# A two-layer transformer trunk: new slot tables for routing, attention's second tile and the rows on VectorE, and the last phase's residual at row 32

## The chip, the cores and the metric

One core of one Trainium2 chip runs the kernel. The metric is the device time of one execution in microseconds (us); the kernel before takes 1504.36 us (median of 3 runs, 1503.44 to 1504.91).

## The reference, cut to what matters

The input `x` is 256 rows (two tiles of 128) of 1024 float32. There are two layers: layer 0 mixes tokens by sliding-window attention (16 heads, 4 key/value heads), layer 1 by HGRN2, a gated linear recurrence of 8 heads. Each is followed by a PEER expert layer, which is where the time goes:

```python
def block(xb):                                   # 128 tokens
    q = (xb @ w_q).reshape(PEER_BLOCK, PEER_HEADS, 2, PEER_HALF)
    s = jnp.einsum('phcd,hckd->phck', q, keys_f)
    sv, si = lax.top_k(s, PEER_TOPK)
    cand = sv[:, :, 0, :, None] + sv[:, :, 1, None, :]
    cv, ci = lax.top_k(cand.reshape(PEER_BLOCK, PEER_HEADS, 256), PEER_TOPK)
...
    expert = i1 * PEER_N_KEYS + i2               # 8 heads x 16 experts of 16384
    gates = jax.nn.softmax(cv, axis=-1)
    u = u_tab[expert]
    act = jax.nn.gelu(jnp.einsum('pd,phkd->phk', xb, u), approximate=False)
    return jnp.einsum('phk,phkd->pd', gates * act, v_tab[expert])
```

Each token picks 128 experts a layer, and each expert is a row `u` and a row `v` of 1024 float32. `h` is the residual stream; the output is its last RMS norm.

## The kernel before

**Slots.** The expert layers are four phases of `PER = 128` slots: phase 0 is layer 0 on tile 0, phase 1 layer 0 on tile 1, phases 2 and 3 layer 1 on tiles 0 and 1. In a slot GpSimd issues one indirect DMA that gathers, for each of the 128 tokens, 8 KB (`u` and `v` of one expert) into one of the `RING = 8` places of `ring`. This is 1.05 MB a slot, 512 slots in all. VectorE then multiplies `u` with the token's row and sums (L1067, "dots"); ScalarE makes gelu and the coefficient, and for TensorE a diagonal matrix (L540, `diag`); TensorE adds the row into PSUM `acc` with two matmuls of `diag` against the 1024 columns of `v` (L1474). A few slots, those in the table `VECTOR_ROWS`, are "rows on VectorE": it adds `coef * v` straight to `h` (L1078), after the dots of the slot behind. Gather n+8 is issued (L520) when row n is added, because it goes to the same place of the ring.

**What stands beside the slots.** Every engine runs one fixed program. After slot q's own work (`foreground`) comes `beside(p, q)`: pieces of the work for the next phase. In phase 0 that is attention on tile 1 (four head groups, the first at `ATTN_HEAD`, the next each `ATTN_PERIOD` slots later), in phases 1 and 2 HGRN (four pairs of heads at slots 8, 28, 48, 68: projection in the first 14 slots, then seven levels, one a slot, each a matmul pair on TensorE (L1363) and four operations on VectorE (L892, L876, L884, L885)). And in every phase it is the routing of the phase's own later heads: unit 0 and 1 are the first two heads, done at the end of the phase before; units 2, 3 and 4 are pairs of heads, done in the slots that `SECOND`, `THIRD` and `FOURTH` name. A `Pair` has the slots of its 32 projection matmuls on TensorE (L1425), of a copy on ScalarE, of the scores on TensorE (L1447), and of eleven pieces on VectorE: four times a top 16 (L933 to L937, `top`), then candidates, two halves of a top 16 of 256, compare, pick, choose (which gives the gathers their indices) and gates.

**Between phases.** At slot 1 of a phase VectorE adds `acc` to `h` (L793, `add_up`), which needs every row of the phase before; TensorE's first row of the phase waits for it (`h_ready`). In phase 3 TensorE then puts `h` of tile 1 into `acc` (L1471), so that the last rows are added onto the residual and the final norm reads `acc` alone. Rows that VectorE adds to `h` later than that would be lost, and phase 3 has none.

**Weights.** SyncE issues the loads of the mixers' and of routing's weights in the program's order, each behind its semaphore waits; it is not held to the slots. `load_route(1, pair)` loads 2.3 MB.

## Time and profile before

| | before |
|---|---|
| runs | 1503.44, 1504.36, 1504.91 us, median 1504.36 |
| the profiled execution | 1506.12 us, its span 1504.2 us |
| moved by DMA | 607.65 MB, mean 404 GB/s |
| TensorE | busy 1336.1 us (89%) |
| VectorE | busy 1097.2 us (73%) |
| ScalarE, GpSimd | busy 658.8 and 591.1 us |
| granted TensorE clock | mean 0.983 |

The profile names engines PE (TensorE), PEld (its weight loads), DVE (VectorE), ACT (ScalarE), POOL (GpSimd) and SP (SyncE). "Released by" or "waited for" is the instruction whose semaphore ended a wait. A window of the trace is given in us from the start of the span.

### The profile page before, as it was taken

Reading aid. Unit: us, or ns where it says so; the run is one execution under the profiler, and the core shown is the slowest. Engines: PE = TensorE matmul, PEld = TensorE weight load, DVE = VectorE, ACT = ScalarE, POOL = GpSimd, SP = SyncE. Lnnn points to the kernel's source line nnn. Section 1 sums busy time; section 2 is a strip of 40 time slices with the busy share of each in tenths; the row PEclk is TensorE's granted clock in tenths of the full one; section 3 lists DMA queues with packets and bytes.
Section 4 is the critical chain, followed back from the end, with each engine's and each line's share of the span. In section 5 each row is a group of like instructions: output and inputs, shape, how many; then the busy total and the mean of one; then the engine's idle time right before and its main releaser. Section 6 shows DMA issues by size and latency. Waiting matters only on the chain.

```text
span 1504.2 us, 15769 instructions
## 1 busy us (share of the span) xinstructions
PE 1336.1 (89%) x4880; PEld 732.9 (49%) x4880; DVE 1097.2 (73%) x2595; ACT 658.8 (44%) x1888; POOL 591.1 (39%) x521
## 2 busy tenths in 40 slices
PE   8999988888999889897899998999899988977787
PEld 5655544433566566463356656656445633422222
DVE  3567997955869879676587887978858696584444
ACT  3325454453454453433455445353445444343334
POOL 0044554443434443243443434334344345344442
PEclk9999999999999999999999999999999999999999
DMA  9599999999999999999999999999999999999997
GB/s 368 209 367 378 383 421 421 422 421 421 422 421 420 421 421 420 422 421 420 421 396 396 397 421 421 421 422 420 418 405 421 367 408 420 422 421 421 422 421 299
DMA packets 83972, 607.65 MB, mean 404 GB/s; under 512 B 9969, under 2 KB 10673, under 8 KB 12081
## 3 DMA queue, kind: packets, MB, share of 16 engines
q0 software_dynamic: 74016, 536.90, 86.9%
q1 hardware_dynamic: 9152, 69.24, 11.2%
q8 instruction: 38, 0.62, 0.2%
q10 hardware_dynamic: 720, 0.52, 0.1%
q14 instruction: 46, 0.37, 0.1%
HBM read 605.57 MB, written 1.05 MB: 403 GB/s over the span
## 4 chain that ended last, share of the span: by engine, by line
DMA 37%; PE 35%; DVE 18%; ACT 6%; issue 3%; POOL 0%; DVEq 0%; POOLq 0%
DMA ring<-experts,idx 36%; PE acc L1474 20%; DVE ring L1067 9%; PE rbank L1425 2%; PE ab L1347 2%; PE ab L1350 2%; ACT diag L540 1%; PE acc L1203 1%; PE y L1214 1%; PE cbank L1425 1%; ACT L654 1%; ACT coef L540 1%; DMA ring<-attn_in 1%; ACT gel L654 1%; DVE si L934 1%
## 5 line engine op out<-in xcount | busy, mean ns | idle before, releaser
L1474 PE MATMUL acc<-ring,diag 128*128 128x512 f32 x1924 | 936.0, 614 | 155.5 <-ACT diag L540 152.0
L520 POOL DMA_INDIRECT ring<-experts,idx x510 | 584.8, 1147 | 835.4 <-PE acc L1474 743.3
L1067 DVE CUSTOM_DVE_ANT_0 ring<-ring,xn 128x1024 f32<-128x1024 f32 x512 | 625.0, 1223 | 266.7 <-DMA ring<-experts,idx 257.4
L1474 PEld LDWEIGHTS acc<-ring,diag 128*128 128x128 f32 x1924 | 339.8, 192 | 555.3 <-ACT diag L540 294.0
L654 ACT ACTIVATE gel<-dots 128x1 f32<-128x1 f32 x512 | 103.6, 202 | 729.9 <-DVE dots L1067 729.0
L540 ACT ACTIVATE diag<-ident,coef 128x128 f32<-128x128 f32 x481 | 193.3, 402 | 15.7
L540 ACT ACTIVATE coef<-gate,gel 128x1 f32<-128x1 f32 x512 | 150.9, 295 | 16.6
L1425 PEld LDWEIGHTS rbank<-xTs,wroute 128*128 128x128 f32 x640 | 89.8, 197 | 44.7 <-issue 44.1
L1425 PE MATMUL rbank<-xTs,wroute 128*128 128x128 f32 x640 | 91.0, 280 | 0.0
L1347 PEld LDWEIGHTS ab<-xTs,wmix 128*128 128x128 f32 x512 | 67.5, 193 | 16.3 <-issue 15.4
L1347 PE MATMUL ab<-xTs,wmix 128*128 128x128 f32 x512 | 69.8, 276 | 0.0
L1350 PE MATMUL ab<-wmix,xTs 128*128 128x256 f32 x256 | 68.1, 380 | 0.0
L654 ACT ACT_TABLE_LOAD x47 | 60.3, 1283 | 0.8
L1350 PEld LDWEIGHTS ab<-wmix,xTs 128*128 128x128 f32 x256 | 44.4, 191 | 13.1 <-issue 10.5
L1067 DVE DVE_READ_ACCUMULATOR2_ANT dots<- 128x1 f32 x512 | 42.1, 82 | 0.0
L1078 DVE SCALAR_TENSOR_TENSOR h<-ring,coef,h 128x1024 f32<-128x1024 f32 x31 | 39.7, 1281 | 1.2 <-ACT coef L540 1.2
L1425 PEld LDWEIGHTS cbank<-xTs,wroute 128*128 128x128 f32 x256 | 32.0, 192 | 10.0 <-issue 10.0
L1403 PE MATMUL y<-wmix,xn 128*128 128x512 f32 x64 | 35.7, 642 | 0.0
L876 DVE TENSOR_TENSOR mix<-mix 128x512 f32<-128x512 f32 x48 | 33.2, 692 | 1.6
L1425 PE MATMUL cbank<-xTs,wroute 128*128 128x128 f32 x256 | 32.3, 275 | 0.0
L1363 PEld LDWEIGHTS cbank<-mix 128*128 128x128 f32 x128 | 19.6, 195 | 15.7 <-issue 15.2
L649 ACT ACT_TABLE_LOAD x20 | 25.7, 1283 | 0.4
(265 smaller groups left out, 1016.0 us busy)
## 6 DMA issues: line engine op xcount, KB each, us to landing
wmix<-hgrn_in SPq DMA_DIRECT2D x29, 1024.0 KB
wroute<-route_w SPq DMA_DIRECT2D x8, 2304.0 KB, 20.3
ring<-experts,idx POOLq DMA_INDIRECT x510
wmix<-hgrn_out SPq DMA_DIRECT2D x7, 1024.0 KB
ring<-attn_in SPq DMA_DIRECT2D x3, 1536.0 KB, 8.5
wmix<-attn_out SPq DMA_DIRECT2D x4, 1024.0 KB, 10.7
ring<-attn_in SPq DMA_DIRECT2D x2, 768.0 KB, 8.3
h<-x SPq DMA_DIRECT2D x2, 512.0 KB, 6.7
```

The lines of the kernel that those rows point to most:

```text
L520: pool.indirect_dma_start(out=ring[:, k * 2 * D:(k + 1) * 2 * D], out_offset=None, in_=experts, in_offset=bass.IndirectOffsetOnAxis(ap=idx ...
L540: return act.activation(to, of, ACT.Copy, scale=scale)
L649: act.activation(ge[:, hs], cvs[:, hs], ACT.Exp, scale=rroute[:, tile:tile + 1]).then_inc(g_exp, 1)
L654: link(act.activation(gel[:, k:k + 1], dots[:, k:k + 1], ACT.Gelu))
L876: dve.tensor_tensor(to, hkq, sufpre, ALU.mult).then_inc(h_factors, 1)
L1067: dve.tensor_tensor_reduce(out=u_rows(k), in0=u_rows(k), in1=xn[:, tile], scale=1.0, scalar=0.0, op0=ALU.mult, op1=ALU.add, accum_out=dots ...
L1078: dve.scalar_tensor_tensor(h[:, tile], v_rows(k), coef[:, c:c + 1], h[:, tile], ALU.mult, ALU.add).then_inc(v_added, 1)
L1347: last = nc.tensor.matmul(ab[:, j, c * P:(c + 1) * P], w[:, k, c * P:(c + 1) * P], xTs[:, 0, key], start=first, stop=end, skip_group_check ...
L1350: last = nc.tensor.matmul(ab[:, j, 2 * P:4 * P], xTs[:, 0, key], w[:, k, 2 * P:4 * P], start=first, stop=end, skip_group_check=True)
L1403: last = nc.tensor.matmul(y[:, j * HALF:(j + 1) * HALF], h_oT(tile)[:, c], wmix[:, UNIT_HOMES, c * D + j * HALF:c * D + (j + 1) * HALF], s ...
L1425: last = nc.tensor.matmul(bank_of(u, c), weights_of(u)[:, (k * RHC + c) * P:(k * RHC + c + 1) * P], xTs[:, 1, k], start=k == 0, stop=k == ...
L1474: last = nc.tensor.matmul(acc[:, j * HALF:(j + 1) * HALF], diag[:, m % DIAGS], v_rows(k)[:, j * HALF:(j + 1) * HALF], start=n % PER == 0 a ...
```

## The change

Tables of slots change, and with them where pieces stand:

- Attention's first group on tile 1 begins 8 slots later (2 for -6) with a period of 21 for 23, so that the last ends where it did (r = 36 for 38 at the output projection).
- `SECOND`, `THIRD` and `FOURTH` have three entries: phase 0, phases 1 and 2 together, phase 3. In phases 1 to 3 the projection of unit 3 leaves slots 0 to 7 (for 22 to 27, in phase 3 for 11 to 25), uses bank `rbank` as the others do, and its VectorE pieces go from slots 17 to 36 to slots 32 to 55. Unit 4 goes from 34 to 62 to 45 to 82.
- Rows on VectorE: 18 a phase in phases 0 to 2 (before 11, 10 and 10), and 7 in phase 3 (before none). Most of the new ones stand in slots 1 to 21 and at 123 and 126; in phases 1 and 2 none stands between 21 and 55.
- The residual of phase 3 is put into `acc` at slot 32, when all rows of VectorE are in `h`.
- SyncE issues `load_route(1, 1)` behind the unit loads of phase 1, so that three route loads follow each other.

```diff
-ATTN_HEAD = -6
-ATTN_PERIOD = 23
+ATTN_HEAD = 2
+ATTN_PERIOD = 21
...
-THIRD = (Pair(spread((19, 31)), 31, 32, (33,) + spread((36, 42), (43, 46)) + (47,), 43),
-         Pair(spread((0, 5), (7, 8)), 10, 11, spread((17, 23), (32, 37)), 33))
+THIRD = (Pair(spread((20, 31)), 31, 32, spread((33, 39), (42, 45), (46, 48)), 43),
+         Pair(spread((22, 28)), 28, 29, spread((32, 36)) + (37,) + spread((39, 43), (54, 56)), 44),
+         Pair(spread((11, 26)), 26, 27, tuple(range(28, 49, 2)), 41))
...
-    return (SECOND, THIRD, FOURTH)[unit - 2][min(p, 1)]
-
-
-VECTOR_ROWS = ((26, 28, 30, 49, 51, 53, 55, 59, 61, 63, 66),
-               (36, 38, 39, 40, 41, 72, 74, 76, 79, 81), (36, 38, 39, 40, 41, 72, 74, 76, 79, 81), ())
+    return (SECOND, THIRD, FOURTH)[unit - 2][(p + 1) // 2]
+
+
+HGRN_ROWS = (1, 5, 11, 13, 15, 17, 19, 21, 55, 56, 57, 75, 77, 93, 94, 96, 123, 126)
+VECTOR_ROWS = ((1, 8, 11, 12, 27, 29, 38, 49, 53, 55, 57, 59, 63, 65, 66, 85, 123, 126), HGRN_ROWS, HGRN_ROWS,
+               (1, 4, 6, 8, 10, 12, 14))
...
-                    elif p == 1 and q == 60:
+                    elif p == 1 and q == 104:
                         load_route(1, 1)
...
-                if n == 3 * PER:
+                if n == 3 * PER + RESIDUAL:
+                    pe.wait_ge(v_added, vector_rows(PHASES * PER))
                     for j in range(2):
                         nc.tensor.matmul(acc[:, j * HALF:(j + 1) * HALF], ident[:], h[:, 1, j * HALF:(j + 1) * HALF],
-                                         start=True, stop=True, skip_group_check=True)
+                                         start=False, stop=True, skip_group_check=True)
                 for j in range(2):
                     last = nc.tensor.matmul(acc[:, j * HALF:(j + 1) * HALF], diag[:, m % DIAGS], v_rows(k)[:, j * HALF:(j + 1) * HALF],
-                                            start=n % PER == 0 and p < 3, stop=True, skip_group_check=True)
+                                            start=n % PER == 0, stop=True, skip_group_check=True)
```

TensorE at the start of phase 0, before: `acc<-ring,diag` x2 is one expert row, `ab<-xTs,wroute` the projection of unit 1, `rbank<-xTs,wroute` that of unit 2, and the transposes into `ab` (L1210) belong to attention's first group.

```order
59 L1474 MATMUL acc<-ring,diag 128x512 x2
60 L1425 MATMUL ab<-xTs,wroute 128x128 x8
61 L1474 MATMUL acc<-ring,diag 128x512 x2
62 L1425 MATMUL ab<-xTs,wroute 128x128 x8
63 L1474 MATMUL acc<-ring,diag 128x512 x2
64 L1447 MATMUL ab<-wroute,rqT 128x128 x2
65 L1474 MATMUL acc<-ring,diag 128x512 x4
66 L1425 MATMUL rbank<-xTs,wroute 128x128 x4
67 L1210 MATMUL ab<-ident,xTs 128x128 x3
```

The same place after the change.

```order
59 L1475 MATMUL acc<-ring,diag 128x512 x2
60 L1425 MATMUL ab<-xTs,wroute 128x128 x16
61 L1475 MATMUL acc<-ring,diag 128x512 x2
62 L1447 MATMUL ab<-wroute,rqT 128x128 x2
63 L1475 MATMUL acc<-ring,diag 128x512 x2
64 L1425 MATMUL rbank<-xTs,wroute 128x128 x4
65 L1475 MATMUL acc<-ring,diag 128x512 x2
```

Row 1 is gone from TensorE, so one row less stands ahead of unit 1's scores, and the transposes have left this place.

TensorE at the start of phase 3, before: L1471 is the residual, `cbank<-xTs,wroute` is unit 3's projection, L1447 the scores of unit 2, and L1417 the broadcast of the final norm's gain.

```order
864 L1425 MATMUL cbank<-xTs,wroute 128x128 x5
865 L1471 MATMUL acc<-h,ident 128x512 x2
866 L1474 MATMUL acc<-ring,diag 128x512 x2
867 L1425 MATMUL cbank<-xTs,wroute 128x128 x5
868 L1447 MATMUL rbank<-wroute,rqT 128x128 x4
869 L1474 MATMUL acc<-ring,diag 128x512 x2
870 L1425 MATMUL cbank<-xTs,wroute 128x128 x6
871 L1417 MATMUL y<-gain_rows,ident 128x128 x8
872 L1474 MATMUL acc<-ring,diag 128x512 x2
873 L1425 MATMUL cbank<-xTs,wroute 128x128 x5
```

The same place after the change.

```order
821 L1425 MATMUL rbank<-xTs,wroute 128x128 x8
822 L1475 MATMUL acc<-ring,diag 128x512 x4
823 L1447 MATMUL rbank<-wroute,rqT 128x128 x4
824 L1417 MATMUL y<-gain_rows,ident 128x128 x8
825 L1475 MATMUL acc<-ring,diag 128x512 x10
826 L1425 MATMUL rbank<-xTs,wroute 128x128 x2
```

The residual and unit 3's projection have left; between the phase's first row and the gain's broadcast stand only the four matmuls of the scores. What has come in their place is on VectorE, at the same point of the program (after `add_up`, L793):

```order
1907 L793 TENSOR_TENSOR h<-h,acc 128x1024
1908 L1067 ISA ring,dots<-ring,xn 128x1024
1909 L1067 ISA dots 128x1
1910 L1078 SCALAR_TENSOR_TENSOR h<-ring,coef,h 128x1024
1911 L1067 ISA ring,dots<-ring,xn 128x1024
1912 L1067 ISA dots 128x1
1913 L774 TENSOR_SCALAR ms<-ss 128x1
1914 L775 RECIPROCAL ims<-ms 128x1
1915 L933 MAX sv<-rbank 128x8
```

Before, the two dots operations stood here without the L1078 between them.

## Rows read from the trace of the kernel before

**Rows 1.** The profile's page: GB/s that DMA moved in 40 equal slices.

```profile
GB/s 368 209 367 378 383 421 421 422 421 421 422 421 420 421 421 420 422 421 420 421 396 396 397 421 421 421 422 420 418 405 421 367 408 420 422 421 421 422 421 299
```

**Rows 2.** Busy time by window; the last column is GB/s.

```profile
0.00:80.00 80.00, 73.57 (x318) 45.32 (x319) 36.57 (x121) 25.81 (x76) 6.12 (x11) 1.00 0.74 291
80.00:180.00 100.00, 92.38 (x390) 55.50 (x389) 75.96 (x198) 42.98 (x126) 43.89 (x37) 0.98 0.97 374
...
760.00:860.00 100.00, 96.48 (x428) 60.23 (x427) 83.03 (x229) 50.13 (x133) 39.62 (x36) 1.00 0.99 393
...
1080.00:1100.00 20.00, 18.28 (x52) 8.61 (x52) 16.64 (x33) 11.78 (x35) 12.01 (x9) 1.00 0.97 388
...
1160.00:1220.00 60.00, 57.20 (x244) 34.46 (x244) 47.82 (x120) 31.03 (x81) 25.00 (x22) 1.00 0.96 379
...
1480.00:1504.20 24.20, 15.88 (x34) 5.58 (x32) 10.46 (x20) 10.98 (x32) 3.87 (x3) 0.98 0.57 232
```

**Rows 3.** Waits over the whole span: us in total, times, longest.

```profile
POOL ring L520 <- PE acc L1474: 743.3, 424, 7.6
```

**Rows 4.** VectorE in order of time, phase 0, slots 2 to 15.

```profile
88.67 0.49 DVE L805 TENSOR_TENSOR xTs<-mix 128x320 f32<-128x320 f32 x1 [2.73 <-PE cbank L1203]
...
97.84 0.30 DVE L933 MAX8 sv<-ab 128x8 f32<-128x128 f32 x1 [6.94 <-PE ab L1447]
...
121.85 0.56 DVE L857 SCALAR_TENSOR_TENSOR xn<-ab,mix 128x384 f32<-128x384 f32 x1 [4.46 <-PE cbank L1298]
131.57 0.30 DVE L933 MAX8 sv<-rbank 128x8 f32<-128x128 f32 x1 [2.67 <-PE rbank L1447]
```

**Rows 5.** TensorE in order of time, phase 0: row 0, a projection, row 1.

```profile
88.47 1.88 PE L1474 MATMUL acc<-ring,diag 128*128 128x512 f32 x4
90.19 1.95 PE L1425 MATMUL ab<-xTs,wroute 128*128 128x128 f32 x16
91.97 1.88 PE L1474 MATMUL acc<-ring,diag 128*128 128x512 f32 x4
```

**Rows 6.** One line's instructions: shortest, median and longest in ns.

```profile
L1078 DVE SCALAR_TENSOR_TENSOR h<-ring,coef,h x31: 1270/1280/1302, 165.4 to 1055.3; 128x1024 f32<-128x1024 f32 x31
...
L991 DVE TENSOR_TENSOR picks<-picks,sif x19: 691/1219/1222, 110.5 to 1332.8; 128x1024 f32<-128x1024 f32 x12, 128x512 f32<-128x512 f32 x7
...
L520 POOL DMA_INDIRECT ring<-experts,idx x510: 935/940/3091, 73.0 to 1475.9; - x170
```

**Rows 7.** Two windows of L1067 (two records a slot), the second again with all engines.

```profile
111.20:173.50 62.30, 29.06 (x48) 1.00 0.96 366
...
878.90:975.90 97.00, 39.40 (x64) 0.98 1.01 421
...
878.90:975.90 97.00, 89.78 (x411) 59.37 (x412) 83.11 (x186) 39.45 (x116) 37.19 (x32) 0.98 1.01 421
```

**Rows 8.** VectorE in order of time, the start of phase 3, its waits.

```profile
1179.66 1.22 DVE L793 TENSOR_TENSOR h<-h,acc 128x1024 f32<-128x1024 f32 x1 [2.79 <-PE acc L1474]
...
1186.75 0.30 DVE L933 MAX8 sv<-rbank 128x8 f32<-128x128 f32 x1 [2.30 <-PE rbank L1447]
...
1191.78 1.28 DVE L780 SCALAR_TENSOR_TENSOR xn<-h,rstd,y 128x1024 f32<-128x1024 f32 x1 [2.08 <-PE y L1417]
```

**Rows 9.** VectorE in order of time, the start of phase 2, its longest waits.

```profile
814.22 1.22 DVE L793 TENSOR_TENSOR h<-h,acc 128x1024 f32<-128x1024 f32 x1 [2.45 <-PE acc L1474]
...
830.47 0.69 DVE L789 TENSOR_TENSOR xTs<-ab,gainT 128x512 f32<-128x512 f32 x1 [3.25 <-PE ab L1198]
```

**Rows 10.** TensorE in order of time, two HGRN levels of phase 1.

```profile
499.91 1.88 PE L1474 MATMUL acc<-ring,diag 128*128 128x512 f32 x4
...
502.93 1.98 PE L1474 MATMUL acc<-ring,diag 128*128 128x512 f32 x4 [0.69 <-ACT diag L540]
```

**Rows 11.** TensorE in order of time at the lower clock, and its window.

```profile
248.52 3.78 PE L1474 MATMUL acc<-ring,diag 128*128 128x512 f32 x4 [4.16 <-ACT diag L540]
...
247.00:253.80 6.80, 5.28 (x12) 3.21 (x13) 4.32 (x8) 6.11 (x18) 2.77 (x2) 0.50 1.01 422
```

More of the change, by code:

```diff
@@ L51 @@
 FIRST_CHUNK = (0, 2, 3, 4, 5)
-HEAD_EXP = (115, 122)
+HEAD_EXP = (115, 124)
+RESIDUAL = 32
 class Pair:
@@ L401, in bank_of @@
                 return ab[:, 0, c * P:(c + 1) * P]
-            if u % UNITS == 3 and u > UNITS:
-                return cbank[:, c * P:(c + 1) * P]
             return rbank[:, c * P:(c + 1) * P]
@@ L476, in _ @@
                         load_route(1, 0)
-                    elif p == 1 and q == 60:
+                    elif p == 1 and q == 104:
                         load_route(1, 1)
-                    elif p == 1 and q == 112:
+                    elif p == 2 and q == 1:
                         load_route(1, 2)
-                    elif p == 2 and q == 2:
+                    elif p == 2 and q == 10:
                         load_route(1, 3)
                     if p == 0:
-                        if q in (34, 57, 80):
-                            load_unit((34, 57, 80).index(q))
+                        if q in (40, 61, 82):
+                            load_unit((40, 61, 82).index(q))
                         elif q == 103:
@@ L597, in attention @@
                     copy(pT[:, 0:HALF], ab[:, 1]).then_inc(a_pT_act, 1)
-                elif r == 33:
+                elif r == 32:
                     act.wait_ge(a_oT_ps, n + 1)
@@ L635, in route_copy @@
                 act.wait_ge(r_proj, chunk_of(u, c) + 1)
-                if u % UNITS == 3 and u > UNITS:
-                    act.wait_ge(r_top, chunk_of(u, c))
-                    copy(rqT[:], bands(cbank[:], RHC)).then_inc(r_qT, 1)
-                elif u % UNITS == 0:
+                if u % UNITS == 0:
                     copy(rqT[:, c], bank_of(u, c)).then_inc(r_qT, 1)
@@ L681, in beside @@
                     route_exp(1)
-                elif q == 91 and p == 0:
+                elif q == 85 and p == 0:
                     act.wait_ge(lb_zero, 1)
@@ L1096, in beside @@
                     route_head(1, FIRST_HEAD_ONE.index(q))
-                if p == 0 and q == 90:
+                if p == 0 and q == 84:
                     dve.tensor_tensor(lbp[:], lbr[:], lbr[:], ALU.subtract).then_inc(lb_zero, 1)
-                elif p == 0 and q == 92:
+                elif p == 0 and q == 87:
                     dve.wait_ge(lb_exp, 1)
@@ L1319, in attention @@
                     ot(n, ab[:, 0])
-                elif 35 <= r < 39:
-                    if r == 35:
+                elif 33 <= r < 37:
+                    if r == 33:
                         pe.wait_ge(a_oT_ready, n + 1)
-                    project_out(n, (r - 35) // 2, (r - 35) % 2, wout0(i))
+                    project_out(n, (r - 33) // 2, (r - 33) % 2, wout0(i))
             def project(n, r):
@@ L1439, in route_begin @@
                     pe.wait_ge(wroute_in[pair_of(u)], 16 * (p // 2 + 1))
-                    pe.wait_ge(r_top, p * CHUNKS + 2 if unit == 3 and p else chunk_of(u, 0))
+                    pe.wait_ge(r_top, chunk_of(u, 0))
                     if u == 2:
```

12 lines of the change are left out of this document (7 added, 5 removed).

## The prediction, made before the kernel ran

> **What bounds the kernel.** I read the page's row of GB/s first [rows 1]. In 27 of its 40 slices it stands at 420 to 422, and never above, so the DMA engines move all they can there, and no engine's work is worth anything in those slices. The bound is bytes, and time can only be won where the rate is below that. The second view, busy time by window, prices those places [rows 2]: a window of length w at r GB/s loses w x (1 - r/421). From 80 to 180 us (374 GB/s) that is 11.2 us, from 760 to 860 (393) 6.7, from 1080 to 1100 (388) 1.6, from 1160 to 1220 (379) 6.0. I call these stretches A, B, C and D, 25.5 us together. The head (0 to 80 us, 291 GB/s, 24.7 us) and the end (1480 to 1504, 232 GB/s, 10.9 us) are lost too, but the change does not reach them.
>
> Third, the waits [rows 3]: GpSimd waits 743 us for TensorE's rows, since a gather needs the place of the row eight slots before. Mostly that is just a full ring. In A, B and D too few gathers are in flight, because the rows behind which they wait are late. So the question for each stretch is which engine is late, and what the change takes from it.
>
> **Prices.** A row on TensorE costs 1.72 us (its first matmul at 88.47, what follows it at 90.19), eight projection matmuls 1.78 us, so 0.22 each [rows 5]. A row on VectorE costs 1.28 us, a "pick" 1.22 [rows 6]. Thirty rows move from TensorE (31 before, 61 now): 51.6 us less there, 38.4 us more on VectorE. Neither number is the gain; the sum goes by stretch.
>
> **A, phase 0, slots 2 to 31.** VectorE waits 2.73 us for the last projection of attention's keys, then 6.94 us for unit 1's scores at 97.84, then 4.46 us for attention's scores and 2.67 us for unit 2's [rows 4]; each time TensorE's queue is behind. Now row 1 no longer stands ahead of unit 1's scores: 1.7 us earlier, 2 us with the two operations of attention that stood behind them. Slots 8 to 31 took 62.3 us [rows 7], of which 7.1 were the last two waits, so 55.2 of work. To that come two rows more (five for three, 2.6 us) and one of attention's rotations (about 1 us, an estimate from its 0.49 us first operation [rows 4] and two smaller ones). That makes 58.8. The two waits should go: rows 8, 11 and 12 are off TensorE (5.2 us) and attention stands eight slots later. 58.8 for 62.3 is 3.5 us, with the head's 2 it is 5.5; I leave 0.5 for new waits. **A gives 5.0 us** (bounds: 0, if the waits come back elsewhere, and 11.2).
>
> **B, phase 1 into 2, slots 120 to 15.** Of its 6.7 us, the slice from 752 to 790 (396 GB/s) holds 37.6 x 25/421 = 2.2 [rows 1]. It is slots 105 to 119, where nothing moves; that stays. In slots 120 to 7 TensorE loses rows 123, 126, 1 and 5 (6.9 us) and unit 3's projection (32 x 0.22 = 7.0 us): 13.9 us less in 16 slots, that is 39.8 us of gathers at 1.05 MB and 421 GB/s (2.49 us each). VectorE's waits there on TensorE, 2.45 us at `add_up` and 3.25 us at a transpose [rows 9], should mostly vanish. Against that VectorE gets six rows up to slot 15 (7.7 us) while two pieces of routing leave for later slots (pick 1.2, and one of like size, estimated): 5.2 us more work for 5.7 us of waits. VectorE comes out even, and TensorE adds its rows soon after the dots instead of late. **B gives 4.5 us** (bounds 0 and 6.7).
>
> **D, phase 2 into 3.** The same, and more: in [rows 8] VectorE waits 2.79 us at `add_up`, 2.30 for unit 2's scores and 2.08 for the final gain, 7.2 us, all behind TensorE's queue, in which the residual (priced as a row, 1.7 us) and sixteen of unit 3's matmuls (3.5 us) stand up to the gain; both leave. VectorE gets nine rows up to slot 15 (11.5 us) and sheds four pieces of routing of 1.2 to 1.8 us (an estimate, from the pick and the top above it: some 6 us). So 5.5 more for 7.2 fewer. **D gives 5.0 us** (bounds 0 and 6.0).
>
> **Slots 24 to 55 of phases 1 and 2** pay. Four rows come back to TensorE there (6.9 us) and 16 of unit 3's matmuls (slots 24 to 27, 3.5 us): 10.4 us more. The window of phase 2 took 97.0 us with TensorE busy 89.78 [rows 7]: 7.2 us spare, 3.2 too few. Five matmuls a slot (1.1 us) fall on HGRN levels, where a slot takes 3.02 us and TensorE waited only 0.69 of them [rows 10]; those four slots end about 0.4 us late each. The ring's slack covers part, so I take **-1.0 us in each of two phases** (bounds 0 and 10.4, if no spare time can be used).
>
> **C** is the last HGRN heads of phase 2. Unit 4's pieces now stand just ahead of them and rows 93, 94 and 96 (3.8 us on VectorE) just behind, where VectorE used to catch up: **-1.5 us** (bounds 0 and 3.8).
>
> **At nothing.** Three route loads in a row move the same bytes in a stretch at the full rate. They have from slot 85 to 120 of phase 1 to arrive, and if the cover were gone each is 2.3 MB, 5.6 us. The residual's new wait at slot 32 is for a row added at slot 15; behind it stand TensorE's rows, and VectorE has caught up by then.
>
> **Sum:** -5.0 - 4.5 - 5.0 + 2.0 + 1.5 = -11.0 us. Against the profiled execution (1506.12 us, of it 1504.2 span) that is 1495.1; that execution is 1.8 us above the median of the runs, 1504.36, from which it is **1493.4**.
>
> **Rivals.**
> 1. *The waits stay (no change).* What VectorE waits for might be ScalarE's or the handoff's latency, and TensorE only the last link. Then new rows fill the waits they were to remove, A, B and D give 1 to 2 each and the payments eat them: 1502 to 1506. For it: 7.7 against 5.7 us in B is a thin margin. Against: in [rows 4, 8] every wait names TensorE.
> 2. *TensorE becomes the bound in slots 24 to 55 (slower).* At the upper bound it loses 20.8 us in two phases against 14.5 of gains, and C 1.5: 1504.4 + 7.8 = 1512. It decides from 7 us a phase on. Against: 89.78 busy of 97.0 [rows 7].
> 3. *Issue of gathers is held back.* The shortest and the median issue are 935 and 940 ns, the longest 3091 [rows 6], so something on the core does disturb a minority of them. If each of the 18 rows that are new to A, B and D held one back by a third of a row's 1.28 us, and it all showed, the gain would shrink by 7.7 to 3.3 us: 1501. Against: over half are undisturbed although dots run in every slot. The Trainium skill, "GPSIMD Engine Reference", section "8. Key points", says that GpSimd's SBUF interfaces contend with VectorE instructions that read two SBUF inputs, which a row on VectorE is; by that page the rows are not free for the gathers.
> 4. *TensorE's clock.* After a 4.16 us wait one row took 3.78 us at a granted clock of 0.50 (1.2 GHz) instead of 1.88 [rows 11]. With 30 fewer rows TensorE idles more. Three such rows in A, B and D would cost 5.7 us: 1499. The Trainium skill, "TensorE: Matmul & The Clock Gate", section "Part 1: The HAM clock gate", says an idle TensorE drops to half rate; by that rule moving rows away has this price.
>
> **Chances.** Forecast, 1488 to 1499: 0.54. Rivals 3 and 4 or gains of half the size, 1499 to 1501.3: 0.17. No change, 1501.4 to 1507.4: 0.14. Slower: 0.10. More than forecast, below 1488, where A alone gives 9: 0.05. So faster by over 0.2% (3 us, about what a measurement of this kernel can tell) 0.76, within it 0.14, slower 0.10. The range 1487 to 1502.5 leaves out under 2 in 10.
>
> **What the profile would show.** A: the wait for attention's scores (4.46) gone, 80 to 180 us at 395 GB/s or more. B and D: 752 to 790 as before, 790 to 860 and 1160 to 1220 above 410, VectorE's waits at L793 and at the gain under 1 us. C and slots 24 to 55: below 421 GB/s where it was 421, TensorE's rows without a wait between them. I am wrong if 80 to 180 stays near 374, if D stays near 379, or if a new low slice opens near 570 or 940 us.

## The result, and the profile after

The changed kernel takes 1500.49 us (median of 13 runs, 1498.48 to 1504.29), the kernel before on the same chip 1503.59 us (13 runs). The ratio is 0.9981 with a 95% interval of 0.9973 to 0.9990: some 3 us, inside the 0.2% that I set as the bound of no difference. The forecast was 1493.4 and "faster by over 0.2%" at 0.76. The result lies in the range (1487.0 to 1502.5), in the bin that the forecast gave 0.17 (gains of half the size, 1499 to 1501.3); the size of the gain was wrong, 3 us for 11.

The page's row of GB/s by slices, to be laid over [rows 1]:

```profile
GB/s 379 200 389 410 355 412 416 421 421 422 422 421 421 415 417 420 421 422 420 419 413 415 421 405 406 421 421 422 401 362 421 422 421 422 421 422 421 422 421 302
```

A slice is 37.5 us. The three at 396 and 397 (752 to 865 us before) are up at 413 to 421, the one at 367 (1166 to 1203) at 422. New low ones stand at 863 to 938 us (405, 406) and at 1050 to 1125 (401, 362; before one slice at 405). In A the slices from 75 to 150 us rise (367 and 378 to 389 and 410), and the next one falls from 383 to 355. Busy time by window, in the columns of [rows 2]:

```profile
80.00:180.00 100.00, 87.95 (x367) 52.66 (x366) 81.33 (x210) 39.59 (x121) 42.43 (x39) 0.97 0.96 383
140.00:180.00 40.00, 35.05 (x151) 21.72 (x150) 33.39 (x79) 18.66 (x58) 17.92 (x15) 0.96 0.91 358
760.00:860.00 100.00, 84.02 (x342) 49.70 (x341) 89.43 (x222) 46.69 (x125) 43.97 (x39) 0.98 1.01 416
880.00:920.00 40.00, 40.00 (x205) 27.97 (x205) 36.49 (x96) 15.52 (x47) 17.02 (x13) 1.00 0.99 391
1080.00:1100.00 20.00, 15.54 (x40) 6.70 (x39) 18.48 (x34) 10.88 (x34) 13.35 (x8) 0.83 0.80 313
1160.00:1220.00 60.00, 45.01 (x170) 25.12 (x169) 58.04 (x135) 26.48 (x76) 32.72 (x25) 0.91 1.01 421
```

By the formula of the prediction, stretch A loses 9.0 us (11.2 before), B 1.2 (6.7), D nothing (6.0), and C 5.1 (1.6). From 880 to 920 us TensorE is busy for all of 40 us and 2.9 us are lost. Of the signs that the forecast named, A stands at 383 for "395 or more", B and D are above 410 as it said, and the new low slices up to 938 us are one of its signs of being wrong.

Windows move when the kernel gets faster, so I made a second account of the traces, by slots: the time at which a gather has landed, less the time that all bytes moved until then take at 421 GB/s. What this adds between two slots was lost there. In us, with the experiments of the next section:

| slots | before | after | e1 | e2 | e3 | e4 | e5 | e6 | e7 | e9 | e11 | e12 | e13 |
|---|---|---|---|---|---|---|---|---|---|---|---|---|---|
| phase 0, 0 to 32 (A) | 10.9 | 8.3 | 8.3 | 6.6 | 4.9 | 12.3 | 6.5 | 6.8 | 9.8 | 6.8 | 9.8 | 6.7 | 8.5 |
| phase 0, 32 to 96 | 0.7 | 2.6 | 1.8 | 1.8 | 0.6 | 1.7 | 1.7 | 1.6 | 1.6 | 1.4 | 1.0 | 1.5 | 1.9 |
| phase 1, 4 to 56 | 0.1 | 0.9 | 0.6 | 0.7 | 1.1 | 1.2 | 0.8 | 0.8 | 1.4 | 0.1 | 1.3 | 0.5 | 0.0 |
| phase 1, 56 to 100 | 0.1 | 0.2 | 0.2 | 0.0 | 0.1 | 0.0 | 0.3 | 0.1 | -0.3 | 0.3 | 3.6 | -0.1 | 0.9 |
| phase 1, 100, to phase 2, 16 (B) | 6.5 | 1.3 | 1.2 | 0.8 | 1.0 | 0.9 | 1.2 | 0.9 | 0.5 | 0.7 | -0.1 | 1.3 | 1.3 |
| phase 2, 16 to 56 | 0.1 | 2.7 | 0.6 | 2.7 | 2.6 | 2.5 | 2.5 | 2.5 | 5.0 | 2.5 | 2.2 | 2.3 | 0.8 |
| phase 2, 56 to 80 | 0.0 | 0.0 | 1.0 | 0.0 | 0.0 | 0.0 | 0.0 | 0.1 | 0.0 | 0.0 | 3.3 | 0.0 | 0.0 |
| phase 2, 80 to 104 (C) | 1.8 | 7.0 | 7.7 | 2.4 | 7.0 | 7.1 | 6.9 | 6.7 | 4.3 | 2.8 | 4.8 | 2.6 | 7.5 |
| phase 3, 0 to 16 (D) | 6.1 | 0.0 | -0.1 | -0.1 | -0.1 | 0.0 | 0.0 | -0.1 | -0.1 | 0.0 | -0.1 | 0.0 | -0.1 |
| phase 3, 16 to 125 | -0.2 | -0.3 | -0.1 | 2.2 | -0.2 | 0.0 | -0.1 | -0.2 | -0.1 | 1.5 | -0.1 | 1.4 | -0.1 |
| all of the span's gathers | 25.9 | 22.4 | 21.0 | 17.0 | 16.6 | 25.6 | 19.6 | 18.8 | 21.9 | 15.9 | 25.6 | 16.0 | 20.5 |

(Two stretches in which every kernel is within 0.3 are left out. The account counts bytes: bytes of a gather that has not landed count as moved. Of the last row, e2, e9 and e12 lose 0.1, 0.5 and 0.0 up to slot 120; the rest stands at the last gathers, see e2.)

Of the waits that the forecast spoke of, the one for attention's scores (4.46 in [rows 4]) and the one for unit 2's (2.67) are gone. At the start of phase 3 VectorE's wait at `add_up` is short (0.86 us; 2.79 in [rows 8]), and it no longer waits for the final norm's gain (2.08 before). VectorE, start of phase 3:

```profile
1177.45 1.22 DVE L793 TENSOR_TENSOR h<-h,acc 128x1024 f32<-128x1024 f32 x1 [0.86 <-PE acc L1475]
...
1185.18 1.28 DVE L780 SCALAR_TENSOR_TENSOR xn<-h,rstd,y 128x1024 f32<-128x1024 f32 x1
```

Three places in the trace of after show what went wrong. **The first**, in A: TensorE, GpSimd and ScalarE around slot 22 of phase 0.

```profile
147.71 1.28 ACT L649 ACT_TABLE_LOAD   x1
...
151.19 1.28 ACT L654 ACT_TABLE_LOAD   x1
```

```profile
149.56 0.83 PE L1425 MATMUL rbank<-xTs,wroute 128*128 128x128 f32 x6
153.50 3.03 PE L1475 MATMUL acc<-ring,diag 128*128 128x512 f32 x4 [3.11 <-ACT diag L543]
```

```profile
156.81 0.97 POOL L523 DMA_INDIRECT ring<-experts,idx  x1 [5.23 <-PE acc L1475]
```

ScalarE loads the table of the exponential, makes unit 2's and attention's exponentials and loads gelu's table back: 4.8 us, 147.71 to 152.48. The diagonal of the next row stands behind. TensorE waits 3.11 us for it and then needs 3.03 us for a row that takes 1.88 in [rows 5], since the clock has fallen: the granted clock from 153.5 to 156.5 us is 0.63, between its levels of 1.2 and 2.4 GHz. GpSimd sits idle for 5.23 us before its next issue, and from 140 to 180 us DMA stands at 358 GB/s.

**The second**, in phase 2: VectorE at HGRN's levels (L892), while unit 3's projection is on TensorE, waits a little at nearly every level.

```profile
881.59 0.45 DVE L892 COPY_PREDICATED mix<-hmask,cbank 128x256 f32<-128x256 uint8 x1 [0.80 <-PE cbank L1363]
...
891.65 0.45 DVE L892 COPY_PREDICATED mix<-hmask,ab 128x256 f32<-128x256 uint8 x1 [0.42 <-PE ab L1363]
```

**The third**, in C: one issue of a gather on GpSimd takes 6.62 us, where the median is 0.94. GpSimd and VectorE in order of time:

```profile
1086.92 1.21 DVE L1067 CUSTOM_DVE_ANT_0 ring<-ring,xn 128x1024 f32<-128x1024 f32 x1
1087.00 6.62 POOL L523 DMA_INDIRECT ring<-experts,idx  x1 [2.07 <-PE acc L1475]
...
1088.06 1.27 DVE L1078 SCALAR_TENSOR_TENSOR h<-ring,coef,h 128x1024 f32<-128x1024 f32 x1
...
1089.26 1.21 DVE L1067 CUSTOM_DVE_ANT_0 ring<-ring,xn 128x1024 f32<-128x1024 f32 x1
...
1090.41 1.27 DVE L1078 SCALAR_TENSOR_TENSOR h<-ring,coef,h 128x1024 f32<-128x1024 f32 x1
...
1091.60 1.21 DVE L1067 CUSTOM_DVE_ANT_0 ring<-ring,xn 128x1024 f32<-128x1024 f32 x1
```

VectorE goes from dots to row to dots without a gap, and only behind the last of them does the issue end, at 1093.62. The gathers behind it wait, and DMA falls to 313 GB/s. Before, the same gather (slot 99 of phase 2) was the longest issue of the kernel too: the 3091 ns of [rows 6].

### The profile page after: what moved, and what is told of

It reads as the page before. It is cut to its first block, busy times and chain, and to the rows that moved or that the text cites. A ratio compares the mean times of both kernels' runs of the same rounds, so it can differ in the third digit from the quotient of the medians.

```text
span 1500.1 us, 15520 instructions
## 1 busy us (share of the span) xinstructions
PE 1300.8 (87%) x4760; PEld 717.7 (48%) x4760; DVE 1130.9 (75%) x2625; ACT 636.4 (42%) x1850; POOL 604.5 (40%) x521
## 3 DMA queue, kind: packets, MB, share of 16 engines
q1 hardware_dynamic: 9152, 69.24, 11.2%
## 4 chain that ended last, share of the span: by engine, by line
PE 32%; DMA 31%; DVE 25%; ACT 7%; issue 5%; POOL 0%; DVEq 0%; POOLq 0%
DMA ring<-experts,idx 31%; PE acc L1475 18%; DVE ring L1067 11%; PE rbank L1425 3%; DVE h L1078 2%; PE ab L1347 1%; PE ab L1350 1%; ACT diag L543 1%; PE acc L1203 1%; ACT L654 1%; PE y L1214 1%; ACT coef L543 1%; DVE si L934 1%; PE y L1403 1%; DVE si L937 1%
## 5 line engine op out<-in xcount | busy, mean ns | idle before, releaser
L1475 PE MATMUL acc<-ring,diag 128*128 128x512 f32 x1804 | 896.4, 623 | 180.1 <-ACT diag L543 172.4
L523 POOL DMA_INDIRECT ring<-experts,idx x510 | 598.2, 1173 | 818.3 <-PE acc L1475 689.6
L1067 DVE CUSTOM_DVE_ANT_0 ring<-ring,xn 128x1024 f32<-128x1024 f32 x512 | 625.2, 1223 | 225.2 <-DMA ring<-experts,idx 218.2
L1475 PEld LDWEIGHTS acc<-ring,diag 128*128 128x128 f32 x1804 | 323.1, 195 | 562.8 <-ACT diag L543 308.4
L543 ACT ACTIVATE diag<-ident,coef 128x128 f32<-128x128 f32 x451 | 181.2, 402 | 14.7
L543 ACT ACTIVATE coef<-gate,gel 128x1 f32<-128x1 f32 x512 | 151.0, 295 | 16.6
L1425 PEld LDWEIGHTS rbank<-xTs,wroute 128*128 128x128 f32 x832 | 114.5, 197 | 59.1 <-issue 58.5
L1425 PE MATMUL rbank<-xTs,wroute 128*128 128x128 f32 x832 | 115.5, 280 | 3.0 <-issue 3.0
L1078 DVE SCALAR_TENSOR_TENSOR h<-ring,coef,h 128x1024 f32<-128x1024 f32 x61 | 78.2, 1283 | 1.2 <-ACT coef L543 1.2
L1067 DVE DVE_READ_ACCUMULATOR2_ANT dots<- 128x1 f32 x512 | 42.1, 82 | 0.0
L1363 PEld LDWEIGHTS ab<-mix 128*128 128x128 f32 x128 | 18.2, 191 | 8.6 <-issue 8.6
```

What stands on the lines that cost most here:

```text
L523: pool.indirect_dma_start(out=ring[:, k * 2 * D:(k + 1) * 2 * D], out_offset=None, in_=experts, in_offset=bass.IndirectOffsetOnAxis(ap=idx ...
L543: return act.activation(to, of, ACT.Copy, scale=scale)
L1067: dve.tensor_tensor_reduce(out=u_rows(k), in0=u_rows(k), in1=xn[:, tile], scale=1.0, scalar=0.0, op0=ALU.mult, op1=ALU.add, accum_out=dots ...
L1078: dve.scalar_tensor_tensor(h[:, tile], v_rows(k), coef[:, c:c + 1], h[:, tile], ALU.mult, ALU.add).then_inc(v_added, 1)
L1363: last = nc.tensor.matmul((cbank[:], ab[:, 1])[level % 2][:, own], keys, queries, start=True, stop=True)
L1425: last = nc.tensor.matmul(bank_of(u, c), weights_of(u)[:, (k * RHC + c) * P:(k * RHC + c + 1) * P], xTs[:, 1, k], start=k == 0, stop=k == ...
```

## Experiments

Each starts from the changed kernel and is timed against the kernel before, in five rounds where no other number is given; the ratio of the changed kernel is 0.9981.

**e1, unit 3's projection earlier.**

```diff
-         Pair(spread((22, 28)), 28, 29, ...
+         Pair(spread((12, 28)), 28, 29, ...
```

> The changed kernel with one edit: in phases 1 and 2 unit 3's 32 projection matmuls stand in slots 12 to 27 (two a slot) instead of 22 to 27 (five or six a slot). Theory, TensorE over the HGRN levels: the changed kernel moves 391 GB/s from 880 to 920 us because TensorE is busy all 40 us there. Half of the matmuls leave slots 22 to 27, so 880 to 920 us rises to 410 or more, 500 to 540 us (411) to 418 or more, and the time falls by 2 to 5 us against the changed kernel (from 1500.5 to 1495.5 to 1498.5). Rival, VectorE's rows 11 to 21 leave it late and that lateness is what the gathers wait for: both windows stay within 5 GB/s of what they were, and the time within 1 us.

Measured: 1500.4 us, ratio 0.9979 (0.9970 to 0.9988). In its trace:

```profile
880.00:920.00 40.00, 40.00 (x182) 26.30 (x182) 35.60 (x96) 16.37 (x50) 17.06 (x14) 1.00 1.01 415
920.00:1080.00 160.00, 148.98 (x617) 92.23 (x615) 131.11 (x302) 72.26 (x195) 60.14 (x53) 0.99 1.01 412
```

From 500 to 540 us it is 414 for 411, short of the 418 expected. The window of phase 2 does what the theory of TensorE said, 391 to 415, and the time does not: what slots 16 to 56 of phase 2 gain (2.7 to 0.6) is for the most part lost in slots 56 to 104 (7.0 to 8.7).

**e2, without the late rows.**

```diff
-HGRN_ROWS = (1, 5, 11, 13, 15, 17, 19, 21, 55, 56, 57, 75, 77, 93, 94, 96, 123, 126)
+HGRN_ROWS = (1, 5, 11, 13, 15, 17, 19, 21, 55, 56, 57, 75, 77, 123, 126)
```

> The changed kernel with rows 93, 94 and 96 of phases 1 and 2 back on TensorE, nothing else. Theory, the issue of gathers is held by VectorE's back to back operations: the one issue on GpSimd that took 6.62 us at 1087.00 takes under 3.2 us, 1080 to 1100 us rises from 313 GB/s to 388 or more, and the time falls by 2.5 to 4 us against the changed kernel (from 1500.5 to 1496.5 to 1498). Rival, the stretch is low because the last HGRN heads make VectorE and with it TensorE's rows late: the stretch stays under 350 GB/s, the time within 1 us, whatever the issue takes.

Measured: 1500.69 us, ratio 0.9977 (0.9969 to 0.9986).

```profile
1080.00:1100.00 20.00, 18.58 (x53) 8.47 (x51) 13.94 (x27) 11.68 (x36) 11.46 (x9) 1.00 0.98 388
```

The long issue is gone (that gather's takes 1.94 us) and the stretch is where it was before the change, 388. In the trace that is 4.6 us less lost; the ratios differ by 0.0004, 0.6 us. So what made C low is shown, its worth in the timed executions is not.

Part of the difference is in the account. Its last gather lands at 1489.5 us for 1492.0, so e2's trace is 2.5 us ahead there and not more: its first gather landed 1.4 us later, and at the end DMA runs dry earlier. The same 10 us, counted back from the last landing, in e2 and after the change:

```profile
1475.00:1485.00 10.00, 8.01 (x18) 2.78 (x17) 5.05 (x9) 3.59 (x12) 3.55 (x3) 1.00 0.74 283
```

```profile
1477.50:1487.50 10.00, 8.00 (x18) 2.77 (x17) 5.00 (x9) 3.59 (x12) 3.50 (x3) 1.00 1.00 411
```

In e2 more of the last gathers' bytes had been moved by then, and yet they land at the same pace, the last four 1.2 to 1.3 us apart in both. The two profiled executions also lie on different sides of their medians (e2's 1499.37 us for 1500.69, the changed kernel's 1501.87 for 1500.49).

**e3, no table switch in slot 22.**

```diff
-                    act.activation(to(g), source(g), ACT.Exp, bias=nm[:, g2, g:g + 1], ...
+                    of = xn[:, 0, g * 192:(g + 1) * 192] if n == ITERS else source(g)
+                    act.activation(to(g), of, kind, bias=nm[:, g2, g:g + 1], ...
```

Here `kind` is Identity for the first group and Exp otherwise; unit 2's exponential is gelu instead (its lines are not shown). The kernel leaves these exponentials out, so its output is not the reference's.

> The changed kernel with part of the computation changed, at slot 22 of phase 0 alone: ScalarE's four exponentials and the sink's of attention's first group are Identity of other data of the same size (the normed rows of tile 0), and unit 2's exponential is gelu, so that no table is loaded there. The number of instructions and their shapes stay. In the changed kernel this block takes 4.8 us from 147.7 us on, of which two table loads are 2.6. Theory, ScalarE's block holds the diagonals and with them TensorE's rows 23 to 27: the block shrinks to about 2.2 us, 140 to 180 us rises from 357 GB/s to 375 or more, the time falls by 1.5 to 3 us against the changed kernel (1500.5). Rival, VectorE is the late one in stretch A (its work in slots 8 to 23 is 42.8 us against 39.8 us of gathers), and the block is covered: the stretch stays at 352 to 365 and the time within 0.8 us.

Measured: 1497.28 us, ratio 0.9964 (0.9951 to 0.9976).

```profile
80.00:180.00 100.00, 89.43 (x376) 52.47 (x376) 84.98 (x223) 38.46 (x124) 45.54 (x39) 1.00 0.99 399
140.00:180.00 40.00, 37.85 (x160) 22.46 (x159) 37.63 (x92) 16.69 (x59) 19.53 (x16) 1.00 1.00 403
```

A rises to 399 GB/s, and loses 4.9 us for 8.3; slots 32 to 96 lose 2.0 less as well. So 3.4 of A's 8.3 us hang on the two table loads, with what follows from them; the other 4.9 do not. The clock stays at 1.00 here too, so this run alone does not part the wait from the clock; e5 does in part.

**e4, rows 8, 11 and 12 of phase 0 back on TensorE.**

```diff
-VECTOR_ROWS = ((1, 8, 11, 12, 27, 29, ...
+VECTOR_ROWS = ((1, 27, 29, ...
```

> The changed kernel with rows 8, 11 and 12 of phase 0 back on TensorE, nothing else: VectorE has 3.8 us less in slots 8 to 13, TensorE 5.2 us more. Theory, VectorE is the late one in stretch A: 80 to 180 us rises from 383 to 390 GB/s or more, the time falls by 1.5 to 3.5 us against the changed kernel (1500.5). Rival one, ScalarE's block at slot 22 decides: 80 to 140 us changes, 140 to 180 us stays under 365. Rival two, TensorE is short there too: VectorE's waits for the scores and for attention's projection come back (2 us or more in all), the stretch falls below 383, the time rises by 1 to 3 us.

Measured: 1504.13 us, ratio 0.9996 (0.9987 to 1.0004), slower than the changed kernel. VectorE in phase 0:

```profile
127.67 0.30 DVE L933 MAX8 sv<-rbank 128x8 f32<-128x128 f32 x1 [6.31 <-PE rbank L1447]
```

With three rows more on TensorE unit 2's scores come so late that VectorE waits 6.31 us for them, and A loses 12.3. My theory, VectorE as the late one, falls, and rival two has it: these three rows earn 4.0 us by the traces and 2.3 by the ratios (0.0015), whose intervals overlap a little.

**e5, spare matmuls over the wait.**

```diff
+                if p == 0 and q == ATTN_HEAD + 21:
+                    pe.wait_ge(a_nm, ITERS + 1)
+                    for _ in range(12):
+                        nc.tensor.matmul(ab[:, 1, 0:P], ident[:], xTs[:, 1, 0], start=True, stop=True)
```

> The changed kernel with one addition: 12 spare 128x128 matmuls (about 2.6 us at 0.22 each, into a part of PSUM that nothing reads before it is overwritten) at slot 23 of phase 0, where TensorE waits 3.11 us for the diagonal behind ScalarE's table switch. Theory, the lower clock after that wait is what makes stretch A dear: row 23 takes 1.9 to 2.0 us instead of 3.03, the granted clock from 140 to 180 us stays at 0.98 or more, that window moves 385 GB/s or more (358 in the changed kernel) and the time falls by 1 to 3 us against the changed kernel (1500.5), with fewer executions above 1502. Rival, the wait itself costs it: the window stays at 350 to 370 at a full clock, and the time within 0.7 us. Other rival, spare matmuls are in the way: the rows behind come later and the time rises.

Measured: 1500.01 us (7 runs, 1499.42 to 1500.68), ratio 0.9976 (0.9964 to 0.9987). Its window, and TensorE in order of time:

```profile
140.00:180.00 40.00, 37.73 (x179) 24.14 (x179) 35.08 (x81) 18.54 (x58) 18.60 (x15) 1.00 0.95 379
```

```profile
150.68 2.84 PE L1511 MATMUL ab<-xTs,ident 128*128 128x128 f32 x24
153.95 1.98 PE L1475 MATMUL acc<-ring,diag 128*128 128x512 f32 x4 [0.43 <-ACT diag L543]
```

The row takes 1.98 us and the clock stays at 1.00. The traces of other kernels, whose program is the same up to slot 123 of phase 0, say more, for after this wait the clock falls in some and not in others. After, e1, e7, e8 and e13: granted clock 0.91 to 0.96 and 358, 377, 349, 359 and 377 GB/s from 140 to 180 us, mean 364. e2, e6 and e10: clock 1.00 and 390, 390 and 383, mean 388. The row of e2, behind the same wait:

```profile
154.69 1.98 PE L1475 MATMUL acc<-ring,diag 128*128 128x512 f32 x4 [3.11 <-ACT diag L543]
```

```profile
140.00:180.00 40.00, 35.05 (x155) 21.57 (x154) 35.03 (x83) 18.56 (x58) 18.34 (x16) 1.00 0.98 390
```

So the wait alone leaves 388 of e3's 403 GB/s (1.4 us), and a fallen clock costs 40 x 24/421 = 2.3 us more on the mean of five, from 1.0 (377 GB/s) to 3.7 (349). The spare matmuls keep the full clock, as the theory said, but the window stays at 379, under the 385 expected: presumably because they stand in TensorE's queue ahead of the rows. The ratio's gain against the changed kernel is within both intervals.

**e6 and e7, the rows of phase 3 and those at the borders back on TensorE**, each by itself.

```diff
-               (1, 4, 6, 8, 10, 12, 14))
+               ())
```

```diff
-HGRN_ROWS = (1, 5, 11, 13, ... 93, 94, 96, 123, 126)
+HGRN_ROWS = (11, 13, ... 93, 94, 96)
```

> The changed kernel with the seven rows of phase 3 (1, 4, 6, 8, 10, 12, 14) back on TensorE; unit 3's projection, the tables of phase 3 and the residual at slot 32 stay as changed. It asks which part of the change gave stretch D its 6 us. Theory one, both were needed (as the prediction reckoned, from all of TensorE's queue): 1160 to 1220 us falls from 421 GB/s to 390 to 410, the time rises by 2 to 5 us against the changed kernel (1500.5). Rival, taking the residual and unit 3's projection out of the first slots was enough (8.7 us of TensorE's work): the stretch stays at 415 or more and the time within 1 us.

> The changed kernel with the rows at the borders of the first three phases back on TensorE: 123 and 126 of phases 0 to 2, and 1 and 5 of phases 1 and 2; nothing else. It asks the same of stretch B (5.5 us gained). Theory one, TensorE's queue at the border was the cause and the rows were needed beside unit 3's projection that left: 760 to 860 us falls from 416 GB/s to 398 to 408, the start of phases 1 and 3 loses a little too, the time rises by 2 to 6 us against the changed kernel (1500.5). Rival, unit 3's projection alone was the cause (7.0 us): 760 to 860 stays at 413 or more and the time within 1 us.

Measured: e6 1501.97 us, 0.9985 (0.9976 to 0.9994); e7 1501.2 us, 0.9984 (0.9975 to 0.9993). The windows of D in e6 and of B in e7:

```profile
1160.00:1220.00 60.00, 53.00 (x192) 28.52 (x191) 49.62 (x123) 32.02 (x86) 29.70 (x25) 1.00 1.01 422
```

```profile
760.00:860.00 100.00, 90.60 (x368) 53.75 (x367) 84.70 (x219) 48.72 (x131) 45.58 (x38) 0.98 1.01 419
```

Both rivals have it: D stays at 422 and B at 419 without these rows. (Elsewhere e7 loses more in slots 16 to 56 of phase 2, 5.0 for 2.7, and less in C, 4.3 for 7.0.) e7 leaves rows 11, 13 and 15 of phase 2 on VectorE, inside B's window; e11 below takes them off too, and B stays at 421. So something else in the change mended both borders, most likely that unit 3's projection (and in phase 3 the residual) left the first slots. That is argued by leaving the rows out, not shown: putting the projection or the residual back by itself was not tried, and routing's pieces on VectorE moved as well.

**e8 and e10, rows 80 to 95 of phase 3 on VectorE**, to measure GpSimd's issue; the lines at slot 79, which make VectorE late first, are e10's alone.

```diff
+               (1, 4, 6, 8, 10, 12, 14) + tuple(range(80, 96)))
+RESIDUAL = 104
+                if p == 3 and q == 79:
+                    for _ in range(5):
+                        link(dve.tensor_tensor(picks[:], picks[:], picks[:], ALU.mult))
```

> A measurement of GpSimd's issue by itself: the changed kernel with rows 80 to 95 of phase 3 on VectorE too, sixteen in a row, where nothing else stands on VectorE (the residual joins at slot 104 for 32, so that they are not lost). VectorE then runs dots and rows back to back, as it did at slot 93 to 96 of phase 2, where one issue took 6.62 us for 0.94. Theory, an issue on GpSimd waits for a gap between VectorE's instructions that read two operands: in slots 80 to 95 several issues take over 2.5 us and some over 6, and DMA falls below 400 GB/s there. Rival, the 6.62 us are of something else at that slot (ScalarE's or SyncE's work): all issues of these slots take under 2.1 us, as the others of the kernel do, and the rate stays at 421.

> A measurement: rows 80 to 95 of phase 3 on VectorE as in the experiment before it (there VectorE had a short wait for a landing in front of every dots, and 19 of 20 issues took 0.94 to 1.84 us), and now five spare products of 128x1024 on VectorE at slot 79, 6.1 us, so that it runs late and finds the data of every slot already there. Theory, an issue is held for as long as VectorE goes from one long two-operand instruction to the next without a wait: issues in slots 80 to 95 take over 5 us (6.62 at slot 99 of phase 2), several in a row, and DMA falls under 400 GB/s. Rival, the 6.62 us come from something else: all issues stay under 2.1 us and the rate at 415 or more.

Measured: one execution each, 1502.47 and 1500.05 us. In both no issue released by these rows takes over 1.84 us, and DMA moves 421 GB/s from 1350 to 1420 us. e8, VectorE and GpSimd:

```profile
1384.72 1.23 DVE L1067 CUSTOM_DVE_ANT_0 ring<-ring,xn 128x1024 f32<-128x1024 f32 x1
1384.93 1.82 POOL L523 DMA_INDIRECT ring<-experts,idx  x1 [0.66 <-DVE h L1078]
...
1385.87 1.28 DVE L1078 SCALAR_TENSOR_TENSOR h<-ring,coef,h 128x1024 f32<-128x1024 f32 x1
```

The issue ends at 1386.75, 0.80 us after the dots and in the middle of the row that follows at once. So long operations back to back are not enough for the 6.62 us; the theory, as I put it, falls. Yet the rival's other cause was not found either. (These issues start 0.21 us or more into dots, the one of slot 99 starts 0.09; the last section has an early one.)

**e9, three edits together** (e1, e2 and e5).

> The changed kernel with the edits of three earlier experiments together: unit 3's projection in slots 12 to 27 of phases 1 and 2, rows 93, 94 and 96 back on TensorE, the 12 spare matmuls at slot 23 of phase 0. By the traces of those three: stretch A loses 6.5 us or less (8.3 in the changed kernel's trace), slots 32 to 40 of phase 2 0.6 (2.7), slots 80 to 104 of phase 2 2.4 to 3.2 (7.0). Theory, the losses are separate and add up: some 7 us less lost in the trace and a median of 1494 to 1497. Rival, gathers that get ahead in one place wait in the next, as slots 56 to 94 did when unit 3's projection was moved, and the executions that are timed do not show what one trace shows: 1497 to 1500.5.

Measured: 1498.65 us (5 runs), ratio 0.9966 (0.9954 to 0.9979). The rival has it: the median is above the theory's 1494 to 1497. A and C lose about what e5 and e2 lost, but slots 16 to 56 of phase 2 lose 2.5 again, although the projection stands earlier; why is not known.

**e11, the rows of before.**

```diff
-HGRN_ROWS = (1, 5, 11, 13, ... 123, 126)
+HGRN_ROWS = (36, 38, 39, 40, 41, 72, 74, 76, 79, 81)
```

(phase 0 has its rows of before too, phase 3 none; those lines are not shown.)

> The changed kernel with the rows on VectorE of the kernel before in all four phases (11, 10, 10 and none) and everything else as changed: routing's and attention's tables, three route loads in a row, the residual at slot 32. It asks what the 30 new rows bring. Theory, as the runs on the phase borders have shown, the gain of stretches B and D came from unit 3's projection and the residual leaving the first slots: B and D keep 5 and 6 us, slots 24 to 55 and 80 to 104 of phases 1 and 2 lose less than in the changed kernel (3.7 and 7.0 us), A loses 10 to 12: the median is 1495 to 1499. Rival, the rows carry the gain: 760 to 860 and 1160 to 1220 us fall back under 405 GB/s and the median is 1501 or more.

Measured: 1507.05 us, ratio 1.0024 (1.0014 to 1.0033): slower than before. B's and D's windows stay at 421 and 422, as the theory said:

```profile
760.00:860.00 100.00, 95.20 (x385) 56.35 (x384) 80.87 (x218) 50.27 (x135) 46.28 (x39) 1.00 1.01 421
1160.00:1220.00 60.00, 56.74 (x211) 31.34 (x210) 48.12 (x127) 30.11 (x85) 29.04 (x25) 1.00 1.01 422
```

TensorE makes 43 and 33 matmul records fewer there than before (428 and 244), and VectorE is busy about as long. A loses 9.8. What it had wrong is the middle: a low place opens behind slot 56 of phases 1 and 2 (3.6 and 3.3 us), where rows 55, 56 and 57 are no longer on VectorE and TensorE has just made unit 4's projection beside HGRN's. In phase 2:

```profile
980.00:1000.00 20.00, 20.00 (x100) 13.89 (x100) 10.36 (x31) 8.82 (x25) 6.41 (x7) 1.00 0.98 362
```

VectorE is busy for 10.36 of 20 us there, and TensorE for all of them. That it is these three rows which fill this place in the changed kernel is read from the window and was not tried by itself.

**e12, fewer rows.** The 23 rows that the runs had shown idle or harmful go, 38 stay, and the spare matmuls are in.

```diff
+HGRN_ROWS = (11, 13, 15, 17, 19, 21, 55, 56, 57, 75, 77)
+VECTOR_ROWS = ((1, 8, 11, 12, 27, 29, 38, 49, 53, 55, 57, 59, 63, 65, 66, 85), HGRN_ROWS, HGRN_ROWS,
+               ())
```

> The changed kernel without the rows that the traces so far found idle: no rows at the borders (123, 126; in phases 1 and 2 also 1, 5, 93, 94, 96) and none in phase 3; rows 11 to 21, 55 to 57, 75 and 77 and phase 0's up to 85 stay; and with the 12 spare matmuls at slot 23 of phase 0. 23 of the 61 rows go back to TensorE. Theory, the gain of the whole change sits in unit 3's projection, the residual and the middle rows: B and D lose under 2 us together, slots 80 to 104 of phase 2 under 3, and the median is 1496.5 to 1499.5, as with three edits together (1498.65). Rival, each border row is worth a little that single traces hide: 1500 to 1503.

Measured: 1498.04 us (5 runs, 1497.52 to 1499.32), ratio 0.9957 (0.9944 to 0.9971). It is faster than both kernels; its interval lies below that of the changed kernel. It makes two edits, and which of them earns how much it cannot say: by themselves e5's, e2's, e6's and e7's moved the ratio by -0.0005, -0.0004, +0.0004 and +0.0003, and together they move it by -0.0024. The windows of A, C and D:

```profile
80.00:180.00 100.00, 90.79 (x395) 55.09 (x394) 82.42 (x213) 40.21 (x123) 42.50 (x38) 0.98 0.98 391
...
1080.00:1100.00 20.00, 18.72 (x53) 8.58 (x53) 14.08 (x28) 12.64 (x38) 12.50 (x10) 1.00 0.95 385
1160.00:1220.00 60.00, 54.48 (x192) 28.96 (x191) 45.76 (x114) 32.10 (x85) 29.15 (x24) 1.00 1.01 420
```

**e13, a quarter of unit 3's projection** in phases 1 and 2. The kernel leaves out 24 of the 32 matmuls, so its output is not the reference's.

```diff
+                if u % UNITS == 3 and UNITS < u < 3 * UNITS:
+                    ks = [k for k in ks if k in (0, KT - 1)]
```

> The changed kernel with work left out: of unit 3's 32 projection matmuls in phases 1 and 2 only 8 are made (two of eight pieces of the sum for each of four columns), at the same slots 22 to 27, so TensorE has 5.3 us less there, and nothing else moves. Theory, TensorE is the bound of slots 24 to 40 in phases 1 and 2: the loss of slots 32 to 40 of phase 2 (2.7 us in every trace so far with the projection there) falls under 0.7 and 880 to 920 us rises from 391 to 412 GB/s or more. Rival, VectorE, late from rows 11 to 21, is: the loss stays over 2 us.

Measured: one execution, 1502.12 us.

```profile
880.00:920.00 40.00, 40.00 (x182) 26.48 (x182) 36.26 (x96) 16.36 (x50) 15.77 (x14) 0.98 1.00 412
```

Slots 32 to 40 of phase 2 lose 0.7 us for 2.7. TensorE is the bound of this stretch; VectorE's rows 11 to 21 are not.

## Why the prediction was wrong

By the account by slots the trace lost 3.5 us less than before; the forecast's terms said 11.0. The 7.5 us that are missing are 2.4 in A, 1.9 behind it, 1.4 in slots 24 to 55 and 3.7 in C, less 1.8 by which B and D gave more, and roundings. Term by term:

**A, forecast -5.0, measured -2.6: wrong.** The waits for the scores went, as reckoned, and rows 8, 11 and 12 were worth it (e4). Without the block named below A gave 6.0 (10.9 to 4.9, e3). The step that failed is "I leave 0.5 for new waits". Moving attention eight slots later took its exponentials, with two table loads, to slot 22. There a block of 4.8 us on ScalarE holds TensorE 3.11 us, and the clock may fall behind it (e3, e5). I never looked at ScalarE in A. This is rival 4's mechanism at one row; it was priced at three rows and 5.7 us, and one row costs 2.3 on the mean where it happens. The Trainium skill, "TensorE: Matmul & The Clock Gate", section "Part 1: The HAM clock gate", says of a kernel's start that the number of slow matmuls varies from run to run for one and the same kernel: the traces show the same in the middle of this one, with 1.98 and 3.03 us for the same row behind the same wait of 3.11. So the changed kernel's trace, in which the clock fell, has some of its loss in A by chance.

**Slots 32 to 96 of phase 0, forecast nothing, measured +1.9.** No term spoke of them. With no table switch at slot 22 this loss is 0.6 (e3), so for the most part it comes after the same block.

**B, -4.5, measured -5.2, and D, -5.0, measured -6.1.** Sizes a little low; but of the two reasons given, one was idle. I credited VectorE's new rows and the projection that leaves with a sum of 13.9 us off TensorE. e6 and e7 show that the 17 rows which they take away gain nothing that shows there, and e11 the same of the other new rows; what is left of the sum is the projection (7.0 us), with the residual in phase 3.

**Slots 24 to 55, forecast +2.0, measured +3.4** (0.8 in phase 1, 2.6 in phase 2): rival 2's mechanism, at a sixth of the 20.8 us that it was priced at. The reckoning, 5 matmuls a slot on HGRN's levels, named the right place and engine (e13). It took phases 1 and 2 as equal; why phase 1 loses so much less of the same program is not settled.

**C, forecast +1.5, measured +5.2: wrong, the largest miss (3.7), and outside the term's own bound of 3.8.** The step read VectorE "used to catch up" and priced the three rows at their own length. What they did was to hold one issue of a gather for 6.62 us (e2: without them 1.94 us and 388 GB/s). That is rival 3, issue of gathers held back, but not as I sized it, a third of a row for each of 18 rows: it fell on one issue. I had the 3.09 us in [rows 6] as the longest of 510 and did not look where it stood. It stood here.

**At nothing**: the three route loads cost nothing (423 GB/s from 690 to 760 us, behind their issue at 684.5), nor does the residual's wait at slot 32 (slots 16 to 125 of phase 3 lose nothing, as before). **Rival 1** is refuted in B and D (the waits shrank or went, and DMA moves 416 and 421 GB/s) and holds in no stretch. Rivals 2, 3 and 4 each came true in part, in different stretches; I had treated them as alternatives and given the sum to none.

Open: what is special in the issue of slot 99 of phase 2; why e2, with 4.6 us less lost in C, is 0.6 us faster by the ratios, while e9 and e12, which contain its edit, are 2.3 and 3.6 us faster than the changed kernel (ratios 0.9966 and 0.9957 for 0.9981); and why DMA runs dry earlier at the end of e2, e9 and e12. No run here came nearer to the forecast than e3 and e12 (1497.28 and 1498.04 us), so a good part of the missing 7.5 us is placed by the traces and not won back in time.

## What to carry to other kernels

When a table of slots moves work from one engine to another, list for every low stretch what leaves it on each engine, and test the pieces singly: here both borders stayed mended without their rows, which points to one projection moved out of the first slots, and taking 23 of the 61 rows back off VectorE cost nothing (e12, with the spare matmuls in). Look too at the engine on which nothing was to change: a block with two table loads lands wherever the rest was moved, and is dear where the ring has no slack. And an extreme of a row of durations (3091 for a median of 940) is a place in the program to be looked up, not a tail to be averaged.
